# Lists moved to expert 12, half of the first gather by tokens, and the last two experts' up products ahead of their down products

## What was changed

It does three things and some small ones. The lists are built while expert 12 runs and not while expert 1 does. The second half of the first gather (feature blocks 4 to 7) is done by tokens (`gather_rest`), copied by ScalarE, turned by two transposes (`turn_rest`) and moved by VectorE at once. In the last two experts TensorE does both up products before both down products, and the chunks are loaded in that order; the last expert has its own bank and tiles for that. Besides, x1 is added into the four banks by products with the identity in item 16 (`seed_x1`), so that the end is a copy, shared by ScalarE and VectorE; the router's second transposes are split into three; the negated maximum is computed behind the choice of experts; and `pick` is signalled by token tile. The diff, cut to its core (`list_extras` holds VectorE's work on the lists, as it was):

```diff
-WARM_UP, KEEP_UP = 14, (1, 3, 1, 6, 3)
+WARM_UP, KEEP_UP = 14, (1, 7, 1)
+LIST_ITEM = 12
+SEED_ITEM = 16
...
-            for g in range(RING + 1, NEXP * CHUNKS):
+            before = (NEXP - 2) * CHUNKS
+            last_a, last_b = range(before, before + CHUNKS), range(before + CHUNKS, NEXP * CHUNKS)
+            ups_first = [*last_a[:UP_CHUNKS], *last_b[:UP_CHUNKS], *last_a[UP_CHUNKS:], *last_b[UP_CHUNKS:]]
+            for g in [*range(RING + 1, before), *ups_first]:
...
+            act.wait_ge(tok_gathered, 1)
+            nc.scalar.activation(xg_tok[:, 0:2 * P], acc[2][:, 0:2 * P], ACT.Copy).then_inc(tok_copied, 1)
...
+            activate(NEXP - 1)
+            copy_gathered(NEXP)
+            copy_activation(NEXP - 1, aT)
+            activate(NEXP)
+            copy_activation(NEXP, aT_b)
+            scale_y(NEXP - 1, bank_cy, slot_w)
+            act.wait_ge(scattered, 4 * (NEXP - 1))
+            scale_y(NEXP, bank_glu, slot_w_b)
...
+                act.wait_ge(scattered, 4 * more + (4 * (NEXP - 1) + 2 * t + 1))
+                nc.scalar.activation(x1[:, t, 0:W], acc[2 * t][:], ACT.Copy).then_inc(out_ready[0], 1)
...
-            chained(nc.vector.memset(ones_f[:], 1.0))
-            move_pair(2)
-            move_pair(3)
+
+            dve.wait_ge(tok_turned, 1)
+            gain = cols[:, C_G2_UP + 4:C_G2_UP + 8].rearrange("p (h j) -> p j h", h=2).unsqueeze(3)
+            nc.vector.tensor_tensor(xgT[:, 4:8].rearrange("p (h j) s -> p j h s", h=2),
+                                    acc[1][:, 0:2 * P].rearrange("p (j h s) -> p j h s", j=2, h=2),
+                                    gain.to_broadcast([P, 2, 2, SLOTS]), ALU.mult).then_inc(pair_ready, 1)
...
+            def list_extras():
...
+            with dve.Fori(1, LIST_ITEM) as n:
                 item(n)
+            list_extras()
+            with dve.Fori(LIST_ITEM, NEXP - 1) as n:
+                item(n)
+
+            activation(NEXP - 1)
+            dve.wait_ge(gathered, NEXP - 1)
+            build_pick_w(slice(NEXP - 2, NEXP - 1))
+            split_pick(NEXP - 1, pickT, slot_w)
+            build_bias_sel(slice(NEXP - 1, NEXP), bias_sel_b)
+            move_gathered(NEXP)
+            activation(NEXP)
+            build_pick_w(slice(NEXP - 1, NEXP))
+            dve.wait_ge(gated_ready, NEXP)
+            split_pick(NEXP, pickT_b, slot_w_b)
+            split_y(NEXP - 1, bank_cy, slot_w)
+            split_y(NEXP, bank_glu, slot_w_b)
...
+                dve.wait_ge(scattered, 4 * more + (4 * (NEXP - 1) + 2 * t + 2))
+                nc.vector.tensor_copy(x1[:, t, W:D], acc[2 * t + 1][:]).then_inc(out_ready[1], 1)
...
-            def transpose_x1_second(t):
-                pe.wait_ge(x1_ready, 3 + t)
-                pe.wait_ge(aux_free[2 + t], len([j for j in range(len(JOBS)) if j % 4 == 2 + t]))
-                for i in range(KD // 2):
-                    k = KD // 2 + i
-                    ins = nc.tensor.transpose(aux[2 + t][:, i * P:(i + 1) * P], x1[:, t, k * P:(k + 1) * P], ident[:])
+            def transpose_x1_second(t, blocks, bank, ready):
+                pe.wait_ge(x1_ready, ready)
+                for i, k in enumerate(blocks):
...
+            transpose_x1_second(0, (4, 5, 6, 7), aux[2], 3)
+            pe.wait_ge(x1_squared, 2)
             pe.wait_ge(wr_scaled, 1)
             for t in range(NT):
                 logit_products(t, 0)
-            transpose_x1_second(0)
+            transpose_x1_second(1, (4, 5), aux[3], 4)
+            transpose_x1_second(1, (6, 7), aux[0], 4)
...
+            def gather_rest():
+
+                for t in range(NT):
+                    for half in range(2):
+                        c = (2 + half) * UP_ROWS * P
+                        ins = nc.tensor.matmul(acc[2][64 * half:64 * half + 64, 0:2 * P], pick[:, t],
+                                               x1[:, t, c:c + UP_ROWS * P],
                                                start=(t == 0), stop=(t == NT - 1), skip_group_check=True)
-                ins.then_inc(pair_gathered, 1)
-
-            keep_up(KEEP_UP[4])
-            pe.wait_ge(pick_ready, 1)
+                ins.then_inc(tok_gathered, 1)
+
+            def turn_rest():
+                pe.wait_ge(tok_copied, 1)
+                for j in range(UP_ROWS):
+                    rows = xg_tok[:, 0:UP_ROWS * P].rearrange("s (p j) -> s j p", j=UP_ROWS)[:, j]
+                    ins = nc.tensor.transpose(acc[1][:, j * P:(j + 1) * P], rows, ident[:])
+                ins.then_inc(tok_turned, 1)
+
+            keep_up(KEEP_UP[2])
...
+            def seed_x1():
+
+                for t in range(NT):
+                    for half in range(2):
+                        nc.tensor.matmul(acc[2 * t + half][:], ident[:], x1[:, t, half * W:(half + 1) * W],
+                                         start=False, stop=True, skip_group_check=True)
...
-                    if first_item and k in (0, 1):
-                        gather_pair(2 + k)
+                    if first_item and k == 0:
+                        gather_rest()
+                    if first_item and k == 1:
+                        turn_rest()
...
-                    if first_item and k == 2:
+                    if list_item and k == 1:
                         list_first()
-                    if first_item and k == 3:
+                    if list_item and k == 3:
                         list_transposes()
-                    if first_item and k == 5:
+                    if list_item and k == 5:
                         list_products()
...
+            for n in range(1, NEXP - 1):
+                slot_of, loads = place(n)
+                up_stage(n, slot_of, loads, first_item=n == 1, rows_apart=n == RING // CHUNKS + 1,
+                         list_item=n == LIST_ITEM)
+                if n > 1:
+                    scatter(n - 1, n == 2)
+                if n == SEED_ITEM:
+                    seed_x1()
+                gather(n + 1)
+                if n == LIST_ITEM:
+                    pe.wait_ge(meta_ready, 1)
+                turn_activation(n)
+                turn_weights(n)
+                pe.wait_ge(xg_tok_ready, n)
+                open_down(bank_cy, bias_sel)
+                pe.wait_ge(aT_ready, n)
+                down_products(0, slot_of, loads, bank_cy, aT, n + 1)
+                down_products(1, slot_of, loads, bank_cy, aT)
+
+            n = NEXP - 1
+            slot_of, loads = place(n)
+            slot_of_b, loads_b = place(NEXP)
+            up_stage(n, slot_of, loads)
+            scatter(n - 1)
+            gather(NEXP)
+            turn_activation(n)
+            turn_weights(n)
+            pe.wait_ge(xg_tok_ready, n)
+            open_down(bank_cy, bias_sel)
+            turn_gathered(NEXP)
+            up_stage(NEXP, slot_of_b, loads_b, sel=bias_sel_b)
+            pe.wait_ge(aT_ready, n)
+            down_products(0, slot_of, loads, bank_cy, aT)
+            turn_activation(NEXP)
+            turn_weights(NEXP)
+            down_products(1, slot_of, loads, bank_cy, aT)
+            open_down(bank_glu, bias_sel_b)
+            pe.wait_ge(aT_ready, NEXP)
+            down_products(0, slot_of_b, loads_b, bank_glu, aT_b)
+            scatter(n)
+            down_products(1, slot_of_b, loads_b, bank_glu, aT_b)
+            scatter(NEXP, turned=pickT_b)
```

More of the change, by code:

```diff
@@ L286, in hybrid_block @@
         chosen3 = sb("chosen3", [P, NT, 3, NEXP], BF16, t)
+        hot_rstd = sb("hot_rstd", [P, NT], F32, t)
+        t = Region(nc, start_ss, end_ss)
+        first = sb("first", [96, 2], F32, t)
+        xt = sb("xt", [96, 3, EXTRA_COLS], F32, t)
+        t = Region(nc, start_rstd, start_rstd + STAT[6] * 4)
         count = sb("count", [96, 4], F32, t)
@@ L367, in hybrid_block @@
         pair_ready = sem("pair_ready")
+        tok_gathered = sem("tok_gathered")
+        tok_copied = sem("tok_copied")
+        tok_turned = sem("tok_turned")
         row_used = sem("row_used")
@@ L389, in hybrid_block @@
         scattered = sem("scattered")
-        out_ready = sem("out_ready")
+        out_ready = [sem(f"out_ready{h}") for h in range(2)]
         stored = sem("stored")
@@ L1149, in _ @@
             for t in range(NT):
-                ins = nc.vector.tensor_scalar(pick[:, t], iota[:], slots[:, t, 0:1], hot_rstd[:, t:t + 1],
-                                              ALU.is_equal, ALU.mult)
-            ins.then_inc(pick_ready, 1)
+                nc.vector.tensor_scalar(pick[:, t], iota[:], slots[:, t, 0:1], hot_rstd[:, t:t + 1],
+                                        ALU.is_equal, ALU.mult).then_inc(pick_ready, 1)
             def build_pick(col):
@@ L1209, in _ @@
             dve.wait_ge(table_ready, 1)
-            dve.wait_ge(pair_gathered, 4)
             build_pick(slice(1, 2))
[L1213 to L1217, removed]
@@ L1231, in _ @@
-            nc.vector.tensor_copy(meta[0:1, :], bank_t[0:1, 128:128 + EXTRA_COLS + 1]).then_inc(meta_ready, 1)
-            dve.wait_ge(meta_ready, 1)
```

(144 more changed lines are left out.)

108 lines of the change are left out of this document (49 added, 59 removed).

## What the kernel has to compute

```python
x1 = x + merged @ w_out
h2 = rms_norm(x1, norm2_g, NORM_EPS)
logits = (x2 @ w_router + b_router)            # x2 is h2, one row per token
top_vals, top_idx = lax.top_k(logits, 4); top_w = softmax(top_vals)
for e in range(32):
    a = clamped_swiglu(x2 @ w_up[e] + b_up[e])           # 1024 -> 2048 -> 1024
    out = out + combine[:, e:e + 1] * (a @ w_down[e] + b_down[e])
return x1 + out
```

## Baseline

| | |
|---|---|
| median of 3 runs | 1197.0 us (1196.31 to 1197.48) |
| profiled execution, its own time | 1196.88 us |
| its span | 1195.1 us |
| granted TensorE clock, mean | 0.996 |
| TensorE busy | 1131.6 us, 95% of the span |
| VectorE, ScalarE, GpSimd busy | 388.3, 277.6, 81.9 us |
| DMA, mean over the span | 377 GB/s, 449.99 MB |
| chain that ended last | PE 62%, DMA 22%, the DMA queue of SyncE 10%, DVE 3% |

### One profiled run, no edit

How to read it: one execution, slowest core, us unless ns; L and a number is a source line. 1 busy time by engine, 2 the same in 40 slices (tenths; PEclk the granted TensorE clock), 3 DMA queues, 4 the chain that set the end, 5 groups by cost and what they waited for, 6 DMA issues and landing times.

```text
span 1195.1 us, 13622 instructions
## 1 busy us (share of the span) xinstructions
PE 1131.6 (95%) x5626; PEld 535.2 (45%) x5626; DVE 388.3 (32%) x715; ACT 277.6 (23%) x430; POOL 81.9 (7%) x99
## 2 busy tenths in 40 slices
PE   8999999999999999999999999999999998999996
PEld 7879988785333333333333333333333332333332
DVE  5767765553222222222222222222222222222222
ACT  6765463442111121111111111111111111111110
POOL 6424340000000000000000000000000000000000
PEclk9999999999999999999999999999999999999999
DMA  7464559987999999999999999999999999999994
GB/s 264 162 219 148 166 169 373 384 341 287 395 426 427 426 428 428 426 426 427 427 427 426 427 426 428 426 428 427 427 426 428 426 427 426 429 426 428 425 428 203
DMA packets 51611, 449.99 MB, mean 377 GB/s; under 512 B 4627, under 2 KB 4755, under 8 KB 26853
## 3 DMA queue, kind: packets, MB, share of 16 engines
q1 hardware_dynamic: 50080, 447.76, 90.9%
q10 hardware_dynamic: 1476, 1.42, 0.4%
HBM read 448.12 MB, written 1.05 MB: 376 GB/s over the span
## 4 chain that ended last, share of the span: by engine, by line
PE 62%; DMA 22%; SPq 10%; DVE 3%; issue 1%; another core or an unknown queue 1%; ACT 1%; POOL 0%; DVEq 0%; POOLq 0%; ACTq 0%
PE aux L1647 22%; DMA ring<-w_up_dram 20%; PE aux L1725 12%; PE acc L1472 12%; SPq L475 9%; PE aux L1567 3%; PE acc L1465 3%; PE acc L1637 2%; PE aux L1579 1%; DMA raw<-w_in_dram 1%; DVE w_lo L894 1%; PE aux L1707 1%; DVE pick_w L1162 1%; PE aux L1675 1%
## 5 line engine op out<-in xcount | busy, mean ns | idle before, releaser
L1647 PE MATMUL aux<-ring,xgT 128*64 128x512 f32 x2048 | 460.3, 596 | 44.6 <-DMA ring<-w_up_dram 44.6
L1647 PEld LDWEIGHTS aux<-ring,xgT 128*64 128x64 f32 x2048 | 142.2, 137 | 335.0 <-issue 243.0
L1725 PE MATMUL aux<-ring,aT 128*64 128x512 f32 x1024 | 232.2, 595 | 0.0
L1237 DVE TENSOR_SCALAR glu<-aux 128x512 f32<-128x512 f32 x32 | 22.1, 692 | 391.2 <-PE aux L1647 391.2
L1725 PEld LDWEIGHTS aux<-ring,aT 128*64 128x64 f32 x1024 | 68.7, 136 | 115.4 <-issue 110.1
L894 DVE TENSOR_TENSOR w_lo<-raw,w_hi 128x1024 fp32r<-128x1024 f32 x80 | 102.1, 1300 | 51.7 <-ACT w_hi L682 51.6
L861 ACT ACTIVATE sig<-glu 128x512 f32<-128x512 f32 x32 | 20.2, 630 | 412.3 <-DVE glu L1237 412.3
L682 ACT ACTIVATE w_hi<-raw 128x1024 fp32r<-128x1024 f32 x80 | 83.7, 1058 | 88.2 <-PE acc L1472 57.8
L867 ACT ACTIVATE y_hi<-aux,slot_w 128x512 fp32r<-128x512 f32 x32 | 22.0, 687 | 259.8 <-PE aux L1725 259.8
L1472 PE MATMUL acc<-w_hi,hT_hi 128*128 128x512 f32 x188 | 76.1, 405 | 1.3 <-DVE hT_lo L906 1.3
L1472 PE MATMUL acc<-w_lo,hT_hi 128*128 128x512 f32 x188 | 73.9, 393 | 0.0
(11 more groups left out here) (303 smaller groups left out, 1035.9 us busy)
## 6 DMA issues: line engine op xcount, KB each, us to landing
ring<-w_up_dram SPq DMA_DIRECT2D x127, 2048.0 KB, 48.4
ring<-w_down_dram SPq DMA_DIRECT2D x64, 2048.0 KB, 48.4
raw<-w_in_dram SPq DMA_DIRECT2D x25, 1024.0 KB, 5.4
raw<-w_branch_dram SPq DMA_DIRECT2D x6, 1024.0 KB, 6.7
raw<-w_kv_dram SPq DMA_DIRECT2D x4, 1024.0 KB, 5.2
raw<-w_out_dram SPq DMA_DIRECT2D x4, 1024.0 KB, 5.5
ring<-w_up_dram SPq DMA_DIRECT2D x2, 1024.0 KB, 5.1
x<-x_dram SPq DMA_DIRECT2D x2, 512.0 KB, 4.2
```

What stands on the lines that cost most here:

```text
L1647: ins = nc.tensor.matmul(bank[64 * half:64 * half + 64, :], xgT[:, k], w_rows[:, c0 + half * W:c0 + (half + 1) * W], start=(k == 0), stop= ...
L1725: ins = nc.tensor.matmul(bank_cy[64 * half:64 * half + 64, :], aT[:, j, 64 * ff_half:64 * ff_half + 64], w_rows[:, half * W:(half + 1) * W ...
```

## Measured

About level: a run takes 0.45% less time than it did.

The median falls from 1197.0 us (1196.31 to 1197.48) to 1191.44 us (1190.98 to 1192.63, 5 runs): a ratio of 0.9955, interval 0.9945 to 0.9966, so 5.6 us faster.

What follows compares the result with a forecast made beforehand. The prediction took the weight stream at 427 GB/s as the limit: front 4.0, order of the last experts 2.5 and split copies 1.2 sum to 7.7 us off 1197.0 us, giving 1189.3 us, range 1186.5 to 1192.5 us.

Steps and rivals of the forecast that it cites:

- The stream sets the end: Weight loads: at 427 GB/s a 2 MB chunk takes 4.9 us; the last chunk's landing plus TensorE's remaining work sets the end.
- Front, 4.0 us: Expert 1: narrower gather and no list work free the first down slot 3.5 us earlier; with router, stream about 4 us ahead.
- The router chain, 0.6 us: Before expert 1: the shorter chain of router work adds about 0.6 us to the stream's lead.
- Lists and seed: Experts 12 and 16: building lists and adding x1 into the banks falls where TensorE waits for weights anyway.
- Tail, both up products ahead of both down products, 2.5 us: Last two experts: only one chunk's 16 products, 3.65 us, follow the last landing in place of 6.2 us; 2.5 us less.
- Tail, split copies, 1.2 us: Kernel end: four final copies over two engines, without the residual add, take about 1.2 us off.
- The rival: Expert 1: added waits idle TensorE, its clock halves, slots free 15 us later, about 1204 us; slower by over 0.2%: 0.03.

## Review

### Why the prediction was right in direction and range, and where it missed

It said 7.7 us less, 1189.3 us; measured are 5.6 us less, 1191.44 us. The main cause of the gain is the one it put first: expert 1 gives its ring slots back sooner, so the weight stream starts its unbroken run sooner. From 280 to 320 us the stream moves 1.86 MB more, 4.4 us at its 427 GB/s, and with the lists and the feature gather put back in expert 1, 3.1 of the 5.6 us are lost. The forecast took off 2.3 us at the end of the kernel that are not there; the range, 1186.5 to 1192.5 us, was wide enough for it.

- **The stream sets the end.** Right. Both kernels move 427 GB/s from 320 us on, and TensorE waits for weights in the last stretch. From the freeing of the first down slot to the landing of the second last chunk 867 us pass in seven of nine traces: 309.31 to 1176.3 us before (1171.36 us plus one chunk of 4.9 us), 304.83 to 1171.66 us in a kernel with the change but the old final copies. In the other two, the kernel after and the one with the old router chain, it is 868.4 and 868.5 us.
- **Front, 4.0 us: expert 1 without the lists and with the narrower gather, and the shorter router chain.** Right and slightly small: the slot is free at 304.73 us in place of 309.31 us, 4.6 us, and the DMA share from 309 to 310 us rises from 0.23 to 0.99. The gather by tokens took 1.3 us where 0.8 us was estimated, against 2.2 us before; the up products, no longer interrupted, took 0.6 us less, which the forecast had not counted. These two nearly cancel, and that was luck. With lists and gather put back in expert 1 the kernel was only 2.4 us faster than before, so they make 3.1 of 5.6 us; with the lists alone put back it was 3.2 us faster, so the lists make 2.3 us.
- **The router chain, 0.6 us.** The start of the first up product moved by 0.8 us. With the chain put back the kernel lost 2.4 us; 1.0 us is the later slot, the other 1.4 us are chunks that land later, by one step more of a kind that all traces have and that is not explained (last section).
- **Lists and seed (x1 added into the four banks) are free in experts 12 and 16, where TensorE waits for weights anyway.** Right in effect, but for the lists not for the reason stated: in the trace before, TensorE's products first wait for weights at 668 us, and the lists are built near 580 us. They used up part of its lead over the stream. The seed runs at 699 us, behind a wait of 1.3 us for weights at 694 us; with the seed taken out again and the old final copies the time stayed as it was.
- **Tail, both up products ahead of both down products, 2.5 us.** Right at the last down product: it ends at 1182.64 us with the old order and at 1180.28 us with the new one, 2.4 us sooner with nearly the same slot times. In the time it was worth 1.4 us (4.2 us faster than before with only the order put back).
- **Tail, split copies, 1.2 us.** Wrong: this is the step that failed. It took the four copies for what sets the end. They are done 1.2 us sooner, but the first store, 3.2 us behind the last down product, is not sooner, and from then on the DMA engines set the pace: while the 1 MB of stores runs, their share is 1.02 at 385 GB/s with the old copies and 1.02 at 381 GB/s with the split ones. The last store is issued 0.5 us sooner and takes up to 2.7 us to land in place of 2.3 us. With the old order, split copies and old ones both take 7.7 us from the last down product to the end. With the copies put back in the new kernel the median stayed at 1191.45 us.
- **What was not seen at all, +1.1 us.** From the last down product to the end the changed kernel takes 8.8 us, not the 6.5 us of the forecast. TensorE's branch around the extra items used to stand ahead of the last scatter; the change put it behind. One 16 KB instruction packet, which started 2.5 us ahead of the last down product's end before, now starts 3.8 us behind it, beside the first stores, and one store issue of SyncE's queue then lasts 1.1 to 1.6 us in place of 0.43 us. With TensorE's part for extra items and that branch left out, no issue is over 0.453 us, 7.7 us pass, and the median is 1190.36 us, 1.1 us less. A fetch behind a branch is what the Trainium skill has in "Runtime: NRT & Kernel Launch", section "Instruction fetch mechanics": instructions come in 16 KiB blocks through a DMA queue, and a taken branch out of the window forces a fetch. The trace agrees with it: one packet of 0.02 MB in the instruction queue, present with the branch and absent without. How the fetch holds up an issue of another engine was not shown, nor was it told apart from the read of the number of extra items that goes with the branch.
- **The rival, that the added waits of expert 1 drop TensorE's granted clock.** It did not occur; the clock is 1.00 from 280 to 320 us.

The sum from the traces: 4.5 us front with router, 2.4 us order, less 1.1 us for the stores, 5.8 us, against 5.6 us measured and 5.9 us between the spans 1195.1 and 1189.2 us of the kernel before and the one with the copies put back.

### What to carry to other kernels

Where a stream at full rate sets the end, ask when its last hole closes: work that delays the freeing of buffers ahead of that moment costs about its full length, and the same work later costs nothing while the reader still leads. At the end, count from the last landing to the first store, then from store to store; faster copies behind the first one gain nothing when the DMA engines are already busy with the stores before. When code is moved at the end of a program, look where its branches end up: a branch beside the last stores brought an instruction fetch there and cost 1.1 us.

### What the runs showed of the hardware that was not expected

**The DMA share falls to one half before the last chunk lands.** It does so for some 5 us. The kernel with the old final copies put back, whose last chunk lands at 1176.6 us:

```profile
1165.00:1170.00 5.00, 4.74 (x26) 1.91 (x24) 0.76 (x2) 0.60 (x1) 0.00 (x0) 1.00 0.98 413
1170.00:1175.00 5.00, 3.88 (x22) 1.26 (x16) 0.75 (x1) 0.69 (x1) 0.00 (x0) 1.00 0.50 213
```

That fits half of the engines having ended their part early, though the rows do not tell one engine from another. The Trainium skill states in "DMA: Bandwidth & Descriptors", section "Why a DMA increments its semaphore by 16 and not by 1": a DMA's engines finish independently and each counts the semaphore only after its own data. By that a chunk is there when its slowest engine is. Bytes per second alone do not tell when a chunk is there.

**Steps of 1.5 us in the landings, at the same bytes per second.** Three chunks issued at 368 to 376 us took this long from issue to landing, first in the kernel with the copies put back, then in the profiled execution of the kernel after:

```profile
DMA to landing us min/median/max: 18.9/20.3/21.8
```

```profile
DMA to landing us min/median/max: 20.4/21.9/23.4
```

For the chunks issued at 356 to 368 us both had shown 14.9/16.4/17.4 us. The lag of 1.5 us does not simply stay. For the chunks issued at 501 to 508 us it is gone, and for those of 550 to 558 us it is back: 34.9/36.5/38.0 against 35.1/36.6/38.0 us, then 39.5/40.9/42.4 against 41.0/42.5/44.0 us.

Every trace has such steps: a chunk lands 6.0 to 6.5 us behind the one before it in place of 4.9 us, and the next time this happens is 200 to 240 us later. From 340 us on there are three of them in seven of the nine traces (at 511, 724 and 956 us in the kernel with the copies put back) and four in two: the kernel after (389, 591, 809 and 1046 us) and the one with the router chain put back (361, 568, 780 and 1017 us). One step more than the others is the lag that is left at the end (1173.22 against 1171.79 us). Of the five executions of the kernel after, two (spans 1190.0 and 1190.5 us) are 0.7 to 1.7 us above the other three, which fits. With the router chain put back all seven executions (spans 1191.3 to 1192.4 us) stand above the 1190 us that the slot time asks for. What makes the steps, and what sets how many fall into the stream, stays open.
